# The channel mixers' input turned before its normalisation, in two halves around the last projection chunk

### What is the reference?

```python
def rmsnorm(x, g):
    y = xf * lax.rsqrt(jnp.mean(xf * xf, axis=-1, keepdims=True) + EPS)
    return (y * g)
def swiglu(x, wg, wu, wd):
    return (jax.nn.silu(x @ wg) * (x @ wu)) @ wd
def moe_swiglu(x, router, wg, wu, wd):
    logits = (xt @ router)
    top_v, top_i = lax.top_k(logits, TOP_K)      # 2 of 8
    w = jax.nn.softmax(top_v, axis=-1)
    ...
    for e in range(N_EXPERTS):
        out = out + comb[:, e:e + 1] * swiglu(xt, wg[e], wu[e], wd[e])
...
    h = h + cross_attn(h, mem, ...)              # ends in a product with xattn_wo
    hn = rmsnorm(h, ffn_norm[l])
    h = h + (swiglu(hn, ...) if l % 2 == 0 else moe_swiglu(hn, ...))
```

### What was edited?

- The transposes `fT0` to `fT3` read `h` as it is, without the reciprocal root. `fT0` and `fT1` (the left 512 columns) stand between the two chunks of `xw1`; `fT2` and `fT3` stand inside the first consumer: in layer 0 after the first 12 of the mixer's matmuls, in layer 1 after a quarter of the router's.
- In layer 0 the drain writes `colu` (ScalarE) and `coll` (VectorE) at once, with the gain. The reciprocal root comes in as the scale of SiLU and as a scalar of the gate product. In layer 1 VectorE drains to `col`, and the router's logits are those of raw rows: the choice of experts reads them so, and the difference of the two top logits is multiplied by the root later. Both row tiles are scaled on ScalarE, for the gather.
- The first chunks of the mixer are split earlier (their slots of `upper` are counted otherwise), and banks and semaphores follow. The diff below leaves out the renumbered banks, the `third` slot index and the parameters passed along.

```diff
...
     _job(f"xw{_i}_1", "dve", 24 + 2 * _i)
-for _i in range(4):
-    _job(f"fT{_i}", "act")
+    for _k in range(2):
+        _job(f"fT{2 * _i + _k}", "dve")
 NAMES = [j[0] for j in JOBS]
...
                 pe.wait_ge(split_done, c + 1 if n is None else 3 * n + half)
-                up, lo = upper[:, q % 3, :], lower[:, q % RING, :]
+                up, lo = upper[:, third(q), :], lower[:, q % RING, :]
                 for t in range(TT):
                     if half == 0 and n is not None:
                         pe.wait_ge(hid_done, TT * (n - 1) + t + 1)
+                    if half == 0 and n is None and t == 1:
+                        last_rows()
                     for k in range(4):
                         x = slice(t * P, (t + 1) * P)
                         kk = 4 * half + k
-                        ins = split_product(pe, banks[t][:, :], colu[:, kk, x], coll[:, kk, x],
+                        ins = split_product(pe, banks[5 + t][:, :], colu[:, kk, x], coll[:, kk, x],
                                             up[:, k * 512:(k + 1) * 512], lo[:, k * 512:(k + 1) * 512],
...
-            pe.wait_ge(col_split, 4)
             part(0, 0, None)
+            last_columns()
             part(0, 1, None)
...
-        def route_on_pe(pe):
-            for t in range(TT):
-                for k in range(KD):
-                    ins = pe.matmul(banks[7][:, t * 8:(t + 1) * 8], col[:, k, t * P:(t + 1) * P], router[:, k * 8:(k + 1) * 8],
+        def route_on_pe(pe, last_rows, last_columns):
+            for k in range(KD):
+                if k == KD // 4:
+                    last_rows()
+                if k == KD // 2:
+                    last_columns()
+                for t in range(TT):
+                    ins = pe.matmul(banks[(7, 5)[t]][:, 0:8], col[:, k, t * P:(t + 1) * P], router[:, k * 8:(k + 1) * 8],
                                     start=(k == 0), stop=(k == KD - 1))
...
                         act.wait_ge(hid_done, TT * (n - 1) + t + 1)
-                    act.activation(gs[:, i % 2, t, :], banks[t][:, 0:256], ACT.Silu).then_inc(silu_done, 1)
+                    act.activation(gs[:, i % 2, t, :], banks[5 + t][:, 0:256], ACT.Silu,
+                                   scale=rstd[:, t:t + 1]).then_inc(silu_done, 1)
             def copy_units(i, n):
                 act.wait_ge(hT_tr, n + 1)
                 if not (isinstance(n, int) and n < 2):
                     act.wait_ge(weights_used, RING + COMMON + 3 * n - 1)
-                act.activation(htu[:, i % 2, :], banks[2][:, :], ACT.Copy).then_inc(units_upper, 1)
+                act.activation(htu[:, i % 2, :], banks[7][:, :], ACT.Copy).then_inc(units_upper, 1)
...
             up(0)
+            first_features()
             up(1)
-            features()
+            last_features()
             up(2)
...
             act.sem_inc(m["y"], 1)
+            if first == MOE_FIRST:
+                wait_tile(act, 1, "xp3")
+            else:
+                act.wait_ge(used, base)
             up(0, 0)
...
                         dve.wait_ge(hT_tr, n - 1)
-                    dve.tensor_tensor(hr[:, i % 2, t, :], gs[:, i % 2, t, :], banks[t][:, 256:512], ALU.mult).then_inc(hid_done, 1)
+                    dve.scalar_tensor_tensor(hr[:, i % 2, t, :], banks[5 + t][:, 256:512], rstd[:, t:t + 1], gs[:, i % 2, t, :],
+                                             ALU.mult, ALU.mult).then_inc(hid_done, 1)
             def units(i, n):
                 dve.wait_ge(units_upper, n + 1)
-                dve.tensor_tensor(htl[:, i % 2, :], banks[2][:, :], f32(htu[:, i % 2, :]), ALU.subtract).then_inc(hT_done, 1)
+                dve.tensor_tensor(htl[:, i % 2, :], banks[7][:, :], f32(htu[:, i % 2, :]), ALU.subtract).then_inc(hT_done, 1)
...
             low(0)
-            low(1)
-            for k in range(4):
-                x, u, w = (y[:, 2 * k:2 * k + 2, :] for y in (col, colu, coll))
-                dve.wait_ge(act_drained[0], len(DRAINS["act"]) - 3 + k)
-                dve.tensor_copy(u, x).then_inc(col_up, 1)
-                dve.wait_ge(col_up, k + 1)
-                dve.tensor_tensor(w, x, f32(u), ALU.subtract).then_inc(col_split, 1)
+            last_half(low)
             low(2)
...
             dve.tensor_scalar(flag[0:1, 0:1], eight[0:1, 10:11], float(P) + 0.5, None, ALU.is_gt).then_inc(flag_ready, 1)
+            dve.wait_ge(rstd_ready[1], 5)
+            link(dve.tensor_tensor(wd[:, 0:2], wd[:, 0:2], rstd[:, 0:2], ALU.mult))
             dve.wait_ge(flag_ready, 1)
...
             low(0, 0)
-            low(1, 0)
             routing()
             onehot_first()
+            low(1, 0)
             low(2, 0)
...
-            def transpose_rows(stage):
-                for i in range(4):
-                    wait_free(pe, l, f"{stage}T{i}")
+            def turn_blocks(stage, src, tiles, t):
+                for i in tiles:
+                    if t == 0:
+                        wait_free(pe, l, f"{stage}T{i}")
                     b = bank(f"{stage}T{i}")
                     for k in range(2):
-                        for t in range(TT):
-                            f = (2 * i + k) * P
-                            ins = pe.transpose(b[:, (k * TT + t) * P:(k * TT + t + 1) * P], row[:, t, f:f + P], ident)
-                    finish(f"{stage}T{i}", ins)
+                        f = (2 * i + k) * P
+                        ins = pe.transpose(b[:, (k * TT + t) * P:(k * TT + t + 1) * P], src[:, t, f:f + P], ident)
+                    if t == TT - 1:
+                        finish(f"{stage}T{i}", ins)
+            def transpose_rows(stage, src=row, tiles=range(4)):
+                for i in tiles:
+                    for t in range(TT):
+                        turn_blocks(stage, src, (i,), t)
...
                 tokens_out("xw0", 23, xor, colr)
-                tokens_out("xw1", 25, xor, colr)
-                pe.wait_ge(row_ready[l], 8)
-                transpose_rows("f")
-                pe.wait_ge(act_drained[l], len(DRAINS["act"]))
-                pe.wait_ge(dve_drained[l], len(DRAINS["dve"]))
+                tokens_out("xw1", 25, xor, colr, (0,))
+                wait_drained(pe, l, "xw0_1")
+                transpose_rows("f", h, (0, 1))
+                tokens_out("xw1", 25, xor, colr, (1,))
+                def last_rows():
+                    wait_drained(pe, l, "xw1_1")
+                    transpose_rows("f", h, (2, 3))
+                def last_columns():
+                    pe.wait_ge(act_drained[l], len(DRAINS["act"]))
+                    pe.wait_ge(dve_drained[l], len(DRAINS["dve"]))
                 if l == 0:
-                    dense_pe(pe)
+                    wait_drained(pe, l, "fT1")
+                    dense_pe(pe, last_rows, last_columns)
                 else:
-                    route_on_pe(pe)
+                    wait_drained(pe, l, "fT1")
+                    route_on_pe(pe, last_rows, last_columns)
                     moe_pe(pe, moe[0], weights_used, MOE_FIRST)
...
-                def features():
-                    scale_rows(5)
-                    drain_transposes(l, "f", C_FFN)
-                def features_and_weights():
-                    features()
+                def first_features():
+                    transposes_upper(l, "f", C_FFN, (0, 1), colu)
+                def last_features():
+                    transposes_upper(l, "f", C_FFN, (2, 3), colu)
+                def rows_and_weights():
+                    act.wait_ge(rstd_ready[l], 5)
+                    for t in range(TT):
+                        A(row[:, t, :], h[:, t, :], ACT.Copy, scale=rstd[:, t:t + 1]).then_inc(row_ready[l], 1)
                     act.wait_ge(route, 3)
                     A(wd[:, 0:2], wd[:, 0:2], ACT.Exp).then_inc(route, 1)
                 if l == 0:
-                    dense_act(act, features)
+                    dense_act(act, first_features, last_features)
                     layer_chunk_upper(act, 1, 0)
                     layer_chunk_upper(act, 1, 1)
                 else:
-                    moe_act(act, moe[0], weights_used, RING + MOE_FIRST, landed, MOE_FIRST, features_and_weights)
+                    moe_act(act, moe[0], weights_used, RING + MOE_FIRST, landed, MOE_FIRST, rows_and_weights)
...
                                               f32(xor[:, 2 * i:2 * i + 2, :]).rearrange("p k n -> p (k n)"), ALU.subtract))
-                add_to_h("xw", ((25,), (26,)))
-                scale_rows(5)
+                layer_chunk_lower(dve, l, 25)
+                for t in range(TT):
+                    add_half("xw", 0, t)
+                for t in range(TT):
+                    half_squares("xw", 0, t)
+                layer_chunk_lower(dve, l, 26)
+                def feature_columns(tiles):
+                    if l == 0:
+                        transposes_lower("f", coll, C_FFN, 16, tiles, colu)
+                        return
+                    for i in tiles:
```

(90 more changed lines are left out.)

### What did one profiled run look like?

The page is one execution under the profiler, slowest core; times in us unless marked ns, Lnnn a source line. Parts: engine busy times, 40 slices in busy tenths (PEclk is TensorE's granted clock), DMA queues, the critical chain, the costliest instruction groups (busy, mean ns, idle before and its releaser), DMA issues.

```text
span 1817.0 us, 24339 instructions
## 1 busy us (share of the span) xinstructions
PE 1689.5 (93%) x8492; PEld 1412.2 (78%) x8492; DVE 1360.3 (75%) x1515; ACT 1086.0 (60%) x1204; POOL 204.6 (11%) x234
## 2 busy tenths in 40 slices
PE   6899888999988997978999999999999999999995
PEld 5778786788876886866888888888888888888784
DVE  5866545444468755545898899899999999999895
ACT  4355443344344554424777777777777777777773
POOL 1843000000037410002000000000000000000200
PEclk8999999999999999978999999999999999999998
DMA  9401342855532123226999999999999999999992
GB/s 359 151 24 70 139 139 93 337 187 186 187 135 93 47 94 139 93 104 248 375 367 386 380 360 383 382 386 381 373 385 374 372 386 373 376 374 361 411 373 92
DMA packets 68697, 475.94 MB, mean 262 GB/s; under 512 B 7543, under 2 KB 9079, under 8 KB 13976
## 3 DMA queue, kind: packets, MB, share of 16 engines
q1 hardware_dynamic: 63816, 453.01, 65.4%
q0 software_dynamic: 4816, 22.08, 3.1%
HBM read 461.82 MB, written 13.24 MB: 261 GB/s over the span
## 4 chain that ended last, share of the span: by engine, by line
PE 81%; DVE 8%; ACT 4%; POOL 3%; issue 2%; DMA 2%; DVEq 0%; POOLq 0%; ACTq 0%; SPq 0%
PE bank L429 23%; PE bank L431 23%; PE bank L430 23%; ACT upper L468 1%; POOL big L2124 1%; PE bank L611 1%; DVE lower L453 1%; DMA skewed_bias<-big 1%; PE bank L1366 1%; DVE xel L943 1%; POOL small L2124 1%; DVE lower L474 1%; PE bank L1436 1%; PE bank L1457 1%; PE bank L1256 1%
## 5 line engine op out<-in xcount | busy, mean ns | idle before, releaser
L474 DVE TENSOR_TENSOR lower<-ring,upper 128x2048 fp32r<-128x2048 f32 x369 | 845.3, 2292 | 145.0 <-ACT upper L468 131.6
L468 ACT ACTIVATE upper<-ring 128x2048 fp32r<-128x2048 f32 x369 | 706.2, 1915 | 115.4 <-PE bank L431 109.1
L429 PE MATMUL bank<-upper,xeu 128*128 128x512 f32 x896 | 360.9, 403 | 6.5 <-DVE xel L943 3.4
L431 PE MATMUL bank<-upper,xel 128*128 128x512 f32 x896 | 351.5, 392 | 0.0
L430 PE MATMUL bank<-lower,xeu 128*128 128x512 f32 x896 | 350.6, 391 | 0.0
L429 PE MATMUL bank<-upper,htu 128*128 128x512 f32 x536 | 209.7, 391 | 4.9 <-DVE htl L957 3.4
L431 PE MATMUL bank<-upper,htl 128*128 128x512 f32 x536 | 208.8, 389 | 0.0
L430 PE MATMUL bank<-lower,htu 128*128 128x512 f32 x536 | 208.7, 389 | 0.0
L429 PEld LDWEIGHTS bank<-upper,xeu 128*128 128x128 f32 x896 | 168.9, 189 | 39.1 <-DVE lower L474 4.1
L431 PEld LDWEIGHTS bank<-upper,xel 128*128 128x128 f32 x896 | 168.9, 188 | 36.2
L430 PEld LDWEIGHTS bank<-lower,xeu 128*128 128x128 f32 x896 | 169.4, 189 | 32.0
(11 more groups left out here) (375 smaller groups left out, 2574.3 us busy)
## 6 DMA issues: line engine op xcount, KB each, us to landing
ring<-in_weights SPq DMA_DIRECT2D x423, 1024.0 KB, 5.0
routed_rows<-g POOLq DMA_DIRECT2D x1, 4096.0 KB, 29.8
lp<-in_lparams POOLq DMA_DIRECT2D x1, 3634.5 KB, 11.7
lp<-in_lparams SPq DMA_DIRECT2D x1, 3584.0 KB, 29.6
memraw<-routed_rows POOLq DMA_DIRECT2D x7, 512.0 KB, 6.1
expert_rows<-xk POOLq DMA_DIRECT2D x7, 512.0 KB, 8.3
skewed_bias<-big SPq DMA_DIRECT2D x1, 1152.0 KB, 19.4
row<-in_mem SPq DMA_DIRECT2D x1, 1024.0 KB, 5.2
```

The lines of the kernel that those rows point to most:

```text
L429: pe.matmul(to, x_up, w_up, start=start, stop=False, skip_group_check=True)
L431: return pe.matmul(to, x_lo, w_up, start=False, stop=stop, skip_group_check=True)
L468: act.activation(upper[:, q % 3, :], ring[:, q % RING, :], ACT.Copy).then_inc(done, 1)
L474: dve.tensor_tensor(lower[:, q % RING, :], ring[:, q % RING, :], f32(upper[:, q % 3, :]), ALU.subtract).then_inc(done, 1)
```

### What were the times without the change?

| | before |
|---|---|
| time, median of 3 | 1820.04 us (1819.8 to 1820.24) |
| profiled execution: time, span | 1818.8 us, 1817.0 us |
| TensorE matmul busy | 1689.5 us (93%) |
| TensorE weight load busy | 1412.2 us (78%) |
| VectorE, ScalarE, GpSimd busy | 1360.3, 1086.0, 204.6 us |
| mean granted TensorE clock | 0.968 |
| chain that ended last, by engine | PE 81%; DVE 8%; ACT 4%; POOL 3%; issue 2%; DMA 2% |

### Faster or slower?

Change in run time: -1.1%.

| | before | after |
|---|---|---|
| time, median of 4 runs | 1820.14 us (1819.8 to 1820.52) | 1799.5 us (1798.2 to 1800.08) |
| ratio | | 0.9887, 95% interval 0.9872 to 0.9903 |
| span of the profiled execution | 1817.0 us | 1796.3 us |
| TensorE matmul busy | 1689.5 us | 1683.4 us |
| VectorE busy | 1360.3 us | 1363.4 us |

A forecast was written before the change was run, and what follows sets the result against it. A serial chain was taken to bound the kernel around the change in each layer, TensorE's matmuls elsewhere. Layer 0's 13 us and layer 1's 9.5 to 10 us make 23 us off 1820: 1797 us, between 1791 and 1803.

The forecast's parts named there:

- Layer 0, forecast 13 us: Between the last projection matmul and the mixer's first: nearly the whole 13.1 us gap goes; sum 13 us saved.
- the transposes: Layer 0: the 16 transposes now stand in TensorE's own queue at 0.11 us each, minus 1.8 us.
- waits: Layer 0: an allowance of 0.8 us, taken off the saving.
- The clock term: Layer 0, the mixer's first 12 or so matmuls at half clock: without the gap about 2.5 us goes too.
- Layer 1, forecast 9.5 to 10 us: From the last projection matmul to the router's end: 16.5 us becomes about 7 us; 9.5 to 10 us saved.
- The multiplication: Layer 1, routing chain: the added multiplication costs 0.3 us by estimate.
- The step that was off: Outside the changed places: TensorE's matmuls bound the kernel and stay as they are.
- The forecast's strongest counter-case: Mixer and dense steps: late VectorE weight splits and the gate product's added scalar give about 1825 us; slower had chance 0.02.

### Why was the prediction right in its main terms, and its saving 2.4 us too large?

The time stayed inside the stated range: 1797 us was forecast, 1799.5 us measured; the saving was forecast as 23 us and is 20.6 us. The main cause of the 20.6 us is that the channel mixer's first matmuls no longer wait for the norm and the steps behind it after the last projection of cross-attention. In layer 0 the gap of 13.1 us between the projection's last matmul and the mixer's first is gone, in which TensorE stood idle for 9.7 us and turned scaled rows for 3.5 us. With it went 2.4 us of half clock, at a price of 1.75 us of transposes between TensorE's matmuls. The stage from the projection's start to the first hidden units went from 53.95 to 40.14 us (means of two and three traces). In layer 1 the stage from the projection's start to the first expert went from 58.9 to 50.1 us. The two stages give 22.6 us, and an untouched stage of layer 1, longer by 2.4 us on the mean, takes part of it back.

- **Layer 0, forecast 13 us.** It was summed from the gap (13.1 us), the half clock behind it (2.5 us), the transposes (minus 1.8 us) and waits (minus 0.8 us). Measured 13.8 us. There were no waits: the second add takes 0.70 us, and the 12 matmuls on the left half cover it with 2.7 us. The transposes cost 0.88 and 0.87 us, as forecast (1.8 us).
- **Which part of the change carries it.** With the early weight splits alone layer 0's stage lost 2.4 us. With raw rows turned in one piece and the early splits it lost 10.9 us. With the halves as well, 13.8 us. So, if the parts simply add, the raw turning with the direct drain into upper and lower parts carries 8.5 of the 13.8 us, of which 7.2 us are the gap and the rest is the clock, and the halves carry 2.9 us; in whole times the kernel without the halves took 1801.69 us and with them 1800.95 us on the same chip, which the spread of single runs covers. No run took the raw turning and the direct drain apart. By the chains, the last add and the norm were 3.4 us of the gap before, and VectorE's separate pass over `col` 5.1 us (315.79 to 320.90), where the direct drain in one piece stands with 2.4 us (0.74 and 1.67).
- **The clock term, forecast 2.5 us.** Measured 2.4 us: with needless work on VectorE that kept TensorE idle for 11.0 us at the same place, the stage grew by 13.4 us, and the first matmuls behind the gap took 0.43 us again instead of 0.23. These are TensorE's two levels, 1.2 and 2.4 GHz. A gap of 4.4 us, in the kernel that turned in one piece, had full clock behind it (0.24 us a matmul); TensorE turned 16 blocks in it and stood idle for 0.78 and 1.74 us only. The Trainium skill's page "TensorE: Matmul & The Clock Gate", in Part 1, has the same two levels and says that the transition comes at a different point from run to run. The traces agree, with 0.66 against 0.91 granted in one stretch of one kernel.
- **Layer 1, forecast 9.5 to 10 us.** The first pair of traces has 10.3 us, the means 8.8 us. The forecast put about 7 us from the projection's end to the router's end, but its terms (transposes 1.8, last add 0.7, drain 1.7, half of the router 3.5 us) add up to 7.7 us before any handover; with 0.3 us for an added multiplication they give 8.5 us saved at most. Measured, with the 0.88 us of transposes ahead of the projection's last chunk counted in, it was 6.1, 7.6 and 6.1 us. The last add isn't on the chain, and the router's last 16 matmuls took 1.94 us in two traces and 3.41 us in one. On the other side, the 16.5 us of the kernel before came from one trace with the router at half clock throughout; a second trace has 14.6 us, as the router's 32 matmuls took 5.27 us there instead of 7.01. So the clock, taken for fixed, was mis-sized on both sides, and that the result is near the forecast is in part luck. The multiplication, for which the forecast had no row, came to 0.3 us: TensorE's two waits between the router and the gather grew from 8.9 to 9.2 us.
- **The step that was off.** The prediction held that elsewhere everything stays as it is. The work did, to 0.1 us in the 177.7 us of the dense mixer; the time of layer 1's untouched mixing stage did not. It took 254.7 and 256.2 us in two traces of the kernel before, and 258.4, 258.7 and 256.5 us in three of the changed kernel. Where it was long, TensorE ran at half clock for a time right behind a wait of 2.46 us that the short ones have as well (582.31 plus 1.74 to 586.50 in the kernel before, 568.21 plus 1.74 to 572.40 in the changed one). In the 6 us behind that wait, 46 matmuls ran at granted 1.00 in the first trace of before, and 21 at 0.50 in the first of the changed kernel. That is what lies between the 24.3 us which the two changed stages gave in the first pair of traces and the 20.7 us between their spans.
- **What stays open.** Putting the stage back to within 1.6 us of its old place in time, with 11 us of padding, left it at 258.8 us, so its place, that closely taken, doesn't set it. The changed kernel's third trace within 0.3 us of the kernel before's second shows that the change doesn't fix it either. But of the six traces of kernels that split the mixer's first weights early (the changed one three times, the turning in one piece, the padding, and the early splits alone), five are long (258.4 to 259.1 us), and both of the kernel before are short. With so few traces it is open whether the earlier splits make the long case more frequent or this is chance; some 2 us of the time hang on it.

The forecast's strongest counter-case had two parts. VectorE too late with its weight splits, so that TensorE waits in the mixer's first steps, did not occur: the changed kernel's chain has TensorE alone from 303 to 326 us. Nor did the added scalar slow the dense steps, which took 177.7 us in both kernels. VectorE's sums of squares and the root ran under matmuls, as they now have until the first SiLU.

### What carries over to other kernels?

A scale per row commutes with every linear step, so a normalisation between two matmul stages can be applied to the result behind the second: the next stage then waits for the last add alone, and the square sums, the root and the scaling run beside it. Look in the same step for a drain that can write the operand's final form at once; here that and the raw turning came to 8.5 us together, and the overlap in halves to 2.9 us. When you size such a change from one trace, count the idle time as fixed and the matmuls behind it as a range between their two clock levels, and cut several traces at common events before you explain a difference of 2 or 3 us.

### What did the runs show of the hardware?

- In the kernel before, layer 1's first 16 transposes took 3.48 us behind 7.3 us of idle time, at a granted clock of 0.55. In the changed kernel 8 took 0.88 us between matmuls at a granted clock of 1.00. That is 0.22 and 0.11 us each. The Trainium skill's page "TensorE: Matmul & The Clock Gate", in Part 4, says that full clock doesn't engage for transposes. Here those in the midst of matmuls ran at the granted clock of 1.00, so in that place the measurement differs from it.
- In layer 0 an idle stretch of 11.0 us was followed by half clock for about 5 us of matmuls. Idle stretches of 0.78 and 1.74 us with 16 transposes between them left the clock full. One of 2.46 us in layer 1 was followed by lowered clock (0.50 to 0.72 granted over 6 us) in five of eight traces and by full clock in three.
